# Differential attention: the factor lambda moves from the coefficients on VectorE into the scaling of the second map on GpSimd

## The diff under test

VectorE no longer multiplies the inverses by `lamvec`. In units of several chunks one small operation with its wait goes; in units of one chunk the reciprocal writes the coefficients at once, behind a wait for an earlier combination. GpSimd's scaling has minus lambda as a second factor beside the coefficient, so that it has two arithmetic operations per element where it had one.

```diff
-        invl = at.sb("invl", [P, 2])
...
-        STEPS = sum(1 if len(u) == 1 else 5 for u in units)
+        STEPS = sum(0 if len(u) == 1 else 4 for u in units)
...
-                            pool.tensor_scalar(pr1[:, i % 3, cut], pr1[:, i % 3, cut], coef[:, i % 2, 1, j:j + 1], None,
-                                               ALU.mult).then_inc(scaled, 1)
+                            pool.tensor_scalar(pr1[:, i % 3, cut], pr1[:, i % 3, cut], coef[:, i % 2, 1, j:j + 1], lamvec[:, 1:2],
+                                           ALU.mult, ALU.mult).then_inc(scaled, 1)
...
-                        own(h, dve.tensor_tensor(invl[:], inv[:], lamvec[:], ALU.mult))
                         dve.tensor_tensor(coef[:, u, :, 0:nj], ex[:, :, 0:nj],
-                                          invl[:].unsqueeze(2).to_broadcast([P, 2, nj]), ALU.mult).then_inc(stat_ok, 1)
+                                          inv[:].unsqueeze(2).to_broadcast([P, 2, nj]), ALU.mult).then_inc(stat_ok, 1)
                     else:
                         dve.wait_ge(exp_ok, (h * CH + upto(i, 4)) * 2)
-                        own(h, dve.reciprocal(inv[:], sums[:, u, :, 0]))
-                        dve.tensor_tensor(coef[:, u, :, 0], inv[:], lamvec[:], ALU.mult).then_inc(stat_ok, 1)
+                        if i >= 2 or later(h):
+                            dve.wait_ge(comb_ok, h * CH + (upto(i - 2, 4) if i >= 2 else 0))
+                        dve.reciprocal(coef[:, u, :, 0], sums[:, u, :, 0]).then_inc(stat_ok, 1)
```

## The computation

```python
def diff_attention(zq, zk, zv, ...):
    ...
    lam = (jnp.exp(jnp.sum(lam_q1 * lam_k1)) - jnp.exp(jnp.sum(lam_q2 * lam_k2)) + lam_init)
    ...
    def attend_block(args):
        qb, blk = args
        scores = jnp.einsum("bqhcd,bkhcd->bhcqk", qb, k)
        ...
        probs = jax.nn.softmax(jnp.where(mask, scores, MASK_VALUE), axis=-1)
        weights = probs[:, :, 0] - lam * probs[:, :, 1]
        return jnp.einsum("bhqk,bkhv->bqhv", weights, v)
```

## The kernel as it stood

| | PE | PEld | DVE (VectorE) | ACT (ScalarE) | POOL (GpSimd) |
|---|---|---|---|---|---|
| busy in the span of 2824.4 us | 2527.5 | 2117.1 | 1974.3 | 1656.0 | 690.6 |
| busy in 1000 to 1100 us | 87.48 | 74.93 | 85.74 | 77.15 | 47.21 |
| busy in 1100 to 1200 us | 79.63 | 67.82 | 86.12 | 68.71 | 51.13 |
| busy in 1200 to 1300 us | 77.13 | 63.98 | 91.67 | 72.28 | 61.55 |
| busy in 1300 to 1400 us | 87.30 | 72.93 | 89.13 | 79.76 | 51.52 |

### Its profile

The page is one execution under the profiler, slowest core; times in us unless marked ns, Lnnn a source line. Parts: engine busy times, 40 slices in busy tenths (PEclk is TensorE's granted clock), DMA queues, the critical chain, the costliest instruction groups (busy, mean ns, idle before and its releaser), DMA issues. The chain is left out here.

```text
span 2824.4 us, 40896 instructions
## 1 busy us (share of the span) xinstructions
PE 2527.5 (89%) x12996; PEld 2117.1 (75%) x12996; DVE 1974.3 (70%) x2756; ACT 1656.0 (59%) x2755; POOL 690.6 (24%) x639
## 2 busy tenths in 40 slices
PE   7999999996883787878879987999999999997998
PEld 5878788775772575757768876888888888886886
DVE  3455546545665889898933547999999999996543
ACT  4637556463222676767732224888888888885442
POOL 0133322335112445454600101000000000002332
PEclk9999999998996898999989987999999999999999
DMA  5656667466774010000053434455555666214442
GB/s 176 212 186 217 233 214 242 154 208 242 272 258 127 23 38 20 27 8 12 9 207 142 149 141 143 149 189 197 186 200 183 235 235 241 114 45 148 135 143 90
DMA packets 187690, 434.42 MB, mean 154 GB/s; under 512 B 14880, under 2 KB 59040, under 8 KB 185504
## 3 DMA queue, kind: packets, MB, share of 16 engines
q1 hardware_dynamic: 155552, 299.44, 31.0%
q0 software_dynamic: 32000, 133.26, 12.8%
HBM read 311.48 MB, written 121.18 MB: 153 GB/s over the span
## 5 line engine op out<-in xcount | busy, mean ns | idle before, releaser
L2171 DVE TENSOR_TENSOR moe_wl<-moe_w,keep_wh 128x1024 fp32r<-128x1024 f32 x564 | 655.6, 1216 | 47.9 <-ACT keep_wh L2097 47.5
L2097 ACT ACTIVATE keep_wh<-moe_w 128x1024 fp32r (+1 forms) x564 | 565.1, 1053 | 62.3 <-PE moe_psU L2253 35.6
L1090 POOL TENSOR_SCALAR att_pr<-att_pr,att_coef 128x512 f32<-128x512 f32 (+3 forms) x160 | 232.1, 1465 | 237.6 <-DVE att_coef L1280 149.1
L606 PE MATMUL in_psM<-in_whi,in_hhi 128*128 128x512 f32 x640 | 256.4, 401 | 24.4 <-ACT in_hhi L373 14.1
L606 PE MATMUL in_psM<-in_wlo,in_hhi 128*128 128x512 f32 x640 | 253.7, 396 | 0.0
L606 PE MATMUL in_psM<-in_whi,in_hlo 128*128 128x512 f32 x640 | 253.3, 396 | 0.0
L1142 ACT ACTIVATE att_pr<-att_psS,att_nm 128x512 f32<-128x512 f32 (+3 forms) x320 | 196.5, 621 | 92.0 <-DVE att_nm L1257 89.9
L485 DVE TENSOR_TENSOR in_wlo<-in_wraw,in_whi 128x2048 fp32r<-128x2048 f32 (+1 forms) x64 | 136.1, 2126 | 138.1 <-ACT in_whi L381 138.1
L1385 PE MATMUL att_psS<-att_khi,att_qs 128*128 128x512 f32 (+3 forms) x320 | 146.0, 457 | 72.9 <-ACT att_pr L1142 69.8
L1257 DVE TENSOR_REDUCE att_nm<-att_psS 128x2 f32<-128x1024 f32 (+3 forms) x160 | 169.9, 1062 | 38.0 <-PE att_psS L1388 22.0
L2068 POOL DMA_INDIRECT moe_x<-xn_rows,keep_xidx x47 | 50.2, 1069 | 484.9 <-PE moe_psT L2245 473.9
(11 more groups left out here) (327 smaller groups left out, 6265.1 us busy)
## 6 DMA issues: line engine op xcount, KB each, us to landing
in_wraw<-w_in SPq DMA_DIRECT2D x48, 1024.0 KB, 6.6
moe_w<-w_gate SPq DMA_DIRECT2D x16, 2048.0 KB, 10.5
moe_w<-w_up SPq DMA_DIRECT2D x16, 2048.0 KB, 15.3
moe_w<-w_down SPq DMA_DIRECT2D x16, 2048.0 KB, 21.1
decayed<-in_o POOLq DMA_DIRECT2D x16, 1796.0 KB, 8.7
rec_qk<-decayed SPq DMA_DIRECT2D x16, 1796.0 KB, 8.3
y_rows<-moe_y POOLq DMA_DIRECT2D x47, 512.0 KB, 4.3
tok<-in_st POOLq DMA_DIRECT2D x80, 256.0 KB, 3.9
```

The source lines that it names most:

```text
L606: last = pe.matmul(out_, l, r, start=(k == 0 and i == 0), stop=(k == KD - 1 and i == 2))
L1090: pool.tensor_scalar(pr1[:, i % 3, cut], pr1[:, i % 3, cut], coef[:, i % 2, 1, j:j + 1], None, ALU.mult).then_inc(scaled, 1)
L2097: act.activation(wh[:, ring(t, n)], raw(n, slot), ACT.Copy).then_inc(wh_ok, 1)
L2171: dve.tensor_tensor(wl[:, ring(t, n)], raw(n, slot), wh[:, ring(t, n)].bitcast(F32), ALU.subtract).then_inc(wl_ok, 1)
```

## On the chip

Run time stayed within half a per cent, down by 0.15%.

The kernel after takes 2816.63 us (median of 20 runs) against 2821.13 us before (20 runs), a ratio of 0.9985 with a 95% interval of 0.9979 to 0.9992: 4.5 us or 0.15% less. The profiled execution has a span of 2815.2 us beside 2824.4 us before. That pair differs by 9.2 us, twice what the timed runs say, and 3.4 us of it lie ahead of the attention's first coefficients (they start at 930.17 us before and at 926.80 us after), where nothing was changed.

The account below looks back on a forecast made before the run. It took VectorE as the attention's busiest engine over most of the stretch, closely followed by TensorE. Of 12.5 us saved there, about 40%, 5 us, would pass on, GpSimd's extra work fitting: 2816.5 us, range 2808 to 2837.

Parts of the forecast that it names:

- two halves: In attention: about 5 us of VectorE's 12.5 us saving passes on; GpSimd's added multiplication fits without setting the period.
- In units of four chunks VectorE would only wait longer.: Chunk 2's maxima start just behind TensorE's scores, so VectorE would wait 0.2 us longer there, gaining nothing.
- The rounds with extra work pass on about 40%, 5 us.: Attention rounds where VectorE also does output norms, means or next head's keys pass on 5 of 12.5 us.
- GpSimd's scaling gets dearer; up to 30% fits.: In attention, one chunk's scaling may grow from 1.6 to about 2.1 us before GpSimd sets the 8.5 us period.
- The forecast's way to the other side: Scaling 1.5 times as long, four chunks 9.6 to 10 us against 8.5: 2840 us; over 0.2% slower had chance 0.26.

Follow-up runs that it names:

- VectorE's part alone: Kernel after with GpSimd's scaling back at one factor, lambda left out of the result: 2821.36 us, ratio 1.0003 to the kernel before.
- GpSimd's alone: Kernel before with a second factor of 1 in GpSimd's scaling, VectorE's coefficients as before: 2819.56 us, ratio 0.9991.

## Looking back

### Why the prediction held, and where a step of it missed

The forecast was 2816.5 us in a range of 2808 to 2837; the kernel takes 2816.63 us, 4.5 us less than before. That the number was met so closely is luck: of its two halves one rests on a wrong place and the other had the wrong sign.

- **Main cause.** VectorE's chain per unit is one operation shorter (0.16 us and the wait for its result, 0.2 us), and where VectorE sets the period this counts in full, as in the rounds of units with two chunks, where it sits idle before none of its operations. Between two kernels that both have the new form of GpSimd's scaling and differ in this operation alone, all the periods of units with two chunks are 0.19 to 0.21 us shorter in all four heads, and one of those with three chunks as much; over the periods that can be compared it is 4.5 us. In the last head, where the clock stays at 1.00, the time from the first unit's coefficients to the last's fell from 86.04 to 85.11 us with VectorE's part alone and rose to 86.46 us with GpSimd's alone; with both it is 85.07 us. The converse was timed: two more such operations in each of the 16 two-chunk units cost 12.2 us (interval 7 to 14), the same added to the 16 four-chunk units 1.0 us (at most 4).
- **What the timed runs leave open.** VectorE's part alone ran at 2821.36 us beside 2822.24 us, a ratio of 1.0003 (0.9993 to 1.0014), and GpSimd's alone at 2819.56 us (0.9991, 0.9978 to 1.0004). Neither is clear of zero; only the two together are. In the trace of VectorE's part alone the period from unit 12 to 13 grew by 0.25 to 0.43 us in each head, 1.35 us in all; with the new form of GpSimd's scaling it did not. The timed runs of VectorE's part alone also had a lower mean granted clock (0.9563 beside 0.9579), which may hide 2 to 3 us (an estimate from the kernel before, whose runs were 1.2 to 1.9 us longer per 0.001 of clock). How the 4.5 us divide between the parts is not settled.
- **"In units of four chunks VectorE would only wait longer."** Right, nearly. With the new form in both kernels, the missing operation shortens the periods from unit 12 on by 0.09, 0.00 and 0.02 us in head 3, where 0.2 us each was saved, and VectorE still waits 0.33 us for scores in the kernel after.
- **"The rounds with extra work pass on about 40%, 5 us."** The sum fits, the place does not. In the last head, which has no means or keys of a next head, the period from unit 5 to 6 holds no norms of the output either. It fell by 0.14 us (4.13 to 3.99) with VectorE's part alone, by 0.19 us between the two kernels with the new form, and grew by 0.40 us with two more operations. The period 12 to 13, with norms of the output but four chunks, passed on under 0.1 of 0.2 us. So the number of chunks decides, not the extra work. The share was a guess: with one more operation in all units 8.9 of 12.5 us came through by the medians, and by the ratio's interval 8 us or more.
- **"GpSimd's scaling gets dearer; up to 30% fits."** This step missed. It got cheaper: the mean of 512 columns fell from 1640 to 860 ns. It was taken for granted that a second multiplication can only add time. The forecast's way to the other side (1.5 times as long, 2840 us) falls with it. Its sum was not sound either: 1.5 times the 6.4 to 6.9 us of four chunks is 9.5 to 10.4 us, so 1.0 to 1.9 us over the period of 8.5 us, and over 16 units 16 to 30 us, of which it took only the least; and its 2840 us lay outside the forecast's own range.
- **What the forecast left out: GpSimd and VectorE hinder each other.** The combination of the two maps on VectorE reads two operands from SBUF. Beside the new form it takes 1.11 us in place of 0.74. With GpSimd scaling a single column per chunk the changed kernel took 2811.31 us, 10.9 us under the kernel before. So some 5 to 6 us more, known to about 4 us, lie in the scaling, and most likely in this contact. The Trainium skill, page "SBUF — State Buffer", section "Who interferes with whom", says that a VectorE instruction with two SBUF inputs and a GpSimd instruction that reads SBUF contend for a port pair, which the first to issue holds for its whole length. By that rule, the trace agrees for GpSimd's normalising of 3.60 us, beside which a combination takes up to 3.92 us; it does not for the old form, whose operations of 1.56 us and more stood back to back and left most combinations at 0.74 us, and there the measurement decides.
- **A saving that did not arrive.** The faster scaling lets GpSimd's normalising of the next head's queries start before VectorE's two combinations in the round behind unit 9, and the period falls from 10.32 to 9.17 us. Made alone, by the new form in unit 9 only, the period fell to 9.37 us and the time did not (ratio 1.0, 0.9991 to 1.0009); taken out of the whole change, the gain stayed (0.9983, 0.9973 to 0.9992). In the trace of the first of these, TensorE ran at 0.50 of its clock (1.2 GHz) two periods on, and that period took 10.2 in place of 8.2 us. Its timed runs had a mean granted clock of 0.9555 beside 0.9575, an estimated 2 to 4 us, where the period saves 2.9 us over three heads. That the shorter period brings the lower clock on is not shown.

### What to carry to other kernels

Find the limiting engine round by round: here the same 0.2 us on VectorE, busy for 86 to 92 of each 100 us, counted in full where the loop had two chunks and hardly at all where it had four. The idle time in front of its next instruction tells which is which. Before an operation is moved to another engine, time its exact form there by itself, since one factor more may change the duration either way. Look at what the two engines do to each other at the same moment: the shorter scaling held up more combinations than the longer one had. And put the mean granted clock of the timed runs beside their times, since a saving of some us can be gone in it.

### What the runs showed of the hardware

- GpSimd's scaling of 128 x 512 float32 in place: 1.57 us with one factor per partition and 0.77 us with two, by their medians over all sizes (1566 and 767 ns, 112 of 160 instructions are of this size); 128 x 128: 0.60 against 0.44 us at the least. The new form is the faster in the runs with either order on VectorE.
- A VectorE combination of 128 x 512 with two operands in SBUF takes 0.74 us. Beside GpSimd's two-factor scaling it takes 1.11 us; beside its one-factor scaling mostly 0.74 and at times 1.19 us; beside its multiplication of two tensors of 128 x 2048 (3.6 us) up to 3.92 us.
- TensorE's clock fell to 0.50 for 3.4 to 10.2 us at a time in all traces of the attention, in changing places, and a period of 8.2 us took 10.2 where it did. Within the runs of the kernel before, 0.001 less of mean granted clock went with 1.2 to 1.9 us more.
